# Norm tiles spread over the first stage, attention's first products ahead of it, and the causal band multiplied into the exponentials by Pool

**Profile.** One profiled execution on the slowest core, in us unless ns is written; L12 is line 12 of the kernel. 1 busy time (PEld: TensorE's weight loads), 2 busy tenths in 40 slices (PEclk: granted clock), 3 DMA queues, 4 the chain that ended last, 5 costly groups with the idle time before them and its releaser, 6 DMA issues.

```text
span 1281.9 us, 24918 instructions; the slowest of 8 cores (1275.1 to 1281.9 us)
## 1 busy us (share of the span) xinstructions
PE 1189.5 (93%) x7488; PEld 611.4 (48%) x7488; DVE 723.8 (56%) x1436; ACT 602.9 (47%) x1387; POOL 78.6 (6%) x121
## 2 busy tenths in 40 slices
PE   3888999999689999999999999899999999999698
PEld 1334445555356666655555555444444444444343
DVE  2899226666846666666666776634333333345465
ACT  2776337767635555555566555433312212135422
POOL 1000000100010000000000000300011210000011
PEclk9888999999889999999999999999999999999799
DMA  8785003410023100033102533560237671043023
GB/s 205 164 192 138 2 1 51 74 35 29 32 50 64 30 10 14 14 52 58 34 19 53 128 91 81 63 59 1 34 29 95 66 70 34 1 148 115 34 116 131
DMA packets 73521, 83.84 MB, mean 65 GB/s; under 512 B 34320, under 2 KB 59152, under 8 KB 73392
## 3 DMA queue, kind: packets, MB, share of 16 engines
q0 software_dynamic: 53472, 42.51, 21.9%
q1 hardware_dynamic: 19920, 39.73, 10.1%
HBM read 95.30 MB, written 16.84 MB: 87 GB/s over the span
## 4 chain that ended last, share of the span: by engine, by line
PE 73%; DVE 10%; issue 6%; ACT 5%; DMA 3%; DVEq 1%; ACTq 0%; SPq 0%; POOL 0%; POOLq 0%
PE bank L461 23%; PE bank L879 9%; PE bank L840 6%; PE bank L921 4%; PE bank L874 4%; PE bank L509 2%; PE bank L690 2%; PE bank L872 2%; PE bank L476 2%; PE bank L893 2%; PE bank L652 2%; PE bank L712 2%; DMA xt<-xs 2%; PE bank L502 2%; PE bank L503 2%
## 5 line engine op out<-in xcount | busy, mean ns | idle before, releaser
L461 PE MATMUL bank<-wbuf,hTo 128*128 128x512 bf16 x1152 | 265.7, 380 | 1.8 <-DVE kqn L1285 1.8
L461 PEld LDWEIGHTS bank<-wbuf,hTo 128*128 128x128 bf16 x1152 | 129.3, 119 | 96.8 <-issue 3.2
L1005 ACT ACTIVATE PT<-bank 128x512 bf16<-128x512 f32 x192 | 104.3, 596 | 43.2 <-PE bank L511 42.8
L879 PE MATMUL bank<-hTo,wfc 128*128 128x512 bf16 x512 | 120.9, 379 | 0.0
L1271 DVE TENSOR_REDUCE ssq<-sqs 128x8 f32<-128x512 f32 x117 | 79.9, 683 | 65.5 <-ACT sqs L994 55.5
L1164 ACT ACTIVATE sg<-bank 128x512 f32<-128x512 f32 x64 | 38.2, 597 | 152.0 <-PE bank L879 152.0
L461 PE MATMUL bank<-wbuf,hTh 128*128 128x512 bf16 x336 | 82.1, 389 | 3.8 <-DVE ubst L1468 3.8
L840 PE MATMUL bank<-hTo,wbuf 128*128 128x512 bf16 x384 | 83.5, 379 | 1.1 <-DVE uaT L1346 0.9
L879 PEld LDWEIGHTS bank<-hTo,wfc 128*128 128x128 bf16 x512 | 50.1, 98 | 60.4
L1284 DVE TENSOR_TENSOR tr<-bank,rs 128x128 f32<-128x128 f32 x117 | 34.1, 292 | 70.8 <-ACT rs L958 60.5
L1565 DVE TENSOR_TENSOR sg<-bank,sg 128x512 f32<-128x512 f32 x32 | 22.1, 692 | 84.6 <-ACT sg L1164 84.6
(11 more groups left out here) (202 smaller groups left out, 2101.2 us busy)
## 6 DMA issues: line engine op xcount, KB each, us to landing
wbuf<-w_in POOLq DMA_DIRECT2D x26, 512.0 KB, 7.1
xt<-xs SPq DMA_DIRECT2D x16, 512.0 KB, 7.1
xr<-xs SPq DMA_DIRECT2D x16, 512.0 KB, 4.0
out<-of POOLq DMA_DIRECT2D x16, 512.0 KB, 2.9
scr<-ost SPq DMA_DIRECT2D x32, 130.0 KB, 1.8
nat<-scr SPq DMA_DIRECT2D x32, 130.0 KB, 2.8
ubst<-xs SPq DMA_DIRECT2D x8, 512.0 KB, 6.5
U<-xs SPq DMA_DIRECT2D x8, 512.0 KB, 7.0
```

The costliest lines, as they stand in the source:

```text
L461: mm = pe.matmul(m.banks[tile % 3], lhsT=m.hsrc(b.L0, 128, b.d, c), rhs=W[:, c, :], start=(c == 0), stop=(c == 7))
L879: mm = pe.matmul(B[2 * p + 1], lhsT=wt[:, goff + c, :], rhs=m.hTo[:, c, tok], start=(c == 0), stop=(c == 7))
L1005: act.activation(out=m.PT[e % 4], in_=m.banks[4 + which], func=AF.Exp, scale=0.125).then_inc(s["ex"], 1)
```

**Timings so far.**

| what | us |
|---|---|
| time, median of 3 runs | 1284.61 (1283.5 to 1449.91) |
| time of the profiled execution | 1283.52 |
| its span, slowest core | 1281.9 (cores 1275.1 to 1281.9) |
| PE busy in the span | 1189.5 (93%) |
| DVE, ACT, Pool busy | 723.8, 602.9, 78.6 |

**Reference program.**

```python
h = rmsnorm(x) * g
qA, kA, vA, zA, qB, kB, vB, aB, zB, gA, gB = split(h @ W_in)
# A: dilated causal window attention, 24 heads of 64 in groups (128,1), (512,4), (2048,16),
#    QK-norm, partial rotary; s masked to a band of 128 steps back
#    dist = blk + a - c ; in_band = (dist >= 0) & (dist <= n_steps)
#    pr = exp(where(mask, s, -inf) - m) ; o = pr @ v / sum(pr) ; groups merged by denominators
yA = (attA * silu(zA)) @ W_projA
# B: gated linear attention, 4 heads, dk 128, dv 256
yB = (rmsnorm_head(gla(qB, kB, vB, gate(aB))) * silu(zB)) @ W_projB
x = x + (sigmoid(gA) * yA + sigmoid(gB) * yB) @ W_out
x = x + (p @ W_ple) * sigmoid(rmsnorm(x) * g_ple @ W_ple_gate)
```

**Patch.**

- Ten of the 32 norm tiles (t from 22 on) go through PE, ACT and DVE later, in steps `X_STEPS`; the loads of x come ahead of the constants, the weight loads wait for the second tile of x, and the squares are written to the tile's own place. `k_proj(0)` comes before `logits(1)`.
- The key and value products of attention's block 0 and the key product of block 1 stand in GLA's steps 13 to 15, and the first turn of ACT and DVE comes ahead of the last GLA norm.
- The mask products are gone from the score steps. Pool multiplies each exponential tile, 128x512 in bf16, by a 0/1 mask, and the value products wait for Pool. Pool's loop over blocks also issues the weight loads that it issued before.
- The merge starts on a quarter of the z gates at a time. In the last stage DVE norms tile J-1 after the sums of tile J, and the gate product of tile 0 comes before the last transposes. The norm gain of that stage is loaded earlier.

```diff
+X_STEPS = ([[0, 1, 2, 3]] + [[4, 5], [6, 7]] + [[t] for t in range(8, 22)] + [[22, 23], [24, 25], [26, 27], []]
+           + [[28], [29], [30], [31], []])
...
+def x_slot(t):
+    return t % 4 if t < 28 else t % 2
...
+def x_bank(t):
+    return 6 + t % 2 if t < 22 else 2
...
-    sp.dma_start(out=m.cbf, in_=m.cbf_d).then_inc(s["const_a"], 16)
-    sp.dma_start(out=m.ngb, in_=m.ng_d).then_inc(s["const_a"], 16)
     x_load(1)
+    sp.dma_start(out=m.cbf, in_=m.cbf_d).then_inc(s["cbf_in"], 16)
+    sp.dma_start(out=m.ngb, in_=m.ng_d).then_inc(s["ngb_in"], 16)
...
-        msk = m.mask4h if b.prev_halo else m.mask4
...
-        pe.matmul(xb, lhsT=m.ident, rhs=msk, start=True, stop=False, skip_group_check=True)
-        pe.matmul(yb, lhsT=m.ident, rhs=msk, start=True, stop=False, skip_group_check=True)
         for pi in range(2):
             hp = 2 * st + pi
             for kk, kt in ((0, pkT), (1, kT)):
                 reg = slice((2 * pi + kk) * 128, (2 * pi + kk + 1) * 128)
-                end = pi == 1 and kk == 1
-                pe.matmul(xb[:, reg], lhsT=kt[0:64, hp, :], rhs=qT[0:64, hp, :], start=False, stop=end,
+                pe.matmul(xb[:, reg], lhsT=kt[0:64, hp, :], rhs=qT[0:64, hp, :], start=True, stop=True,
                           skip_group_check=True)
-                mm = pe.matmul(yb[:, reg], lhsT=kt[64:128, hp, :], rhs=qT[64:128, hp, :], start=False, stop=end,
+                mm = pe.matmul(yb[:, reg], lhsT=kt[64:128, hp, :], rhs=qT[64:128, hp, :], start=True, stop=True,
                                skip_group_check=True)
...
-        pe.wait_ge(s["ex"], e + 1)
+        pe.wait_ge(s["masked"], e + 1)
...
-            project(a, a.kt, 512, "k_mm")
+        if a is not None and i >= 2:
+            attn_project(nc, m, s, a, a.kt, 512, "k_mm")
...
-            project(a, a.vt, 1024, "v_mm")
...
-        if i == 0:
-            gla_last()
+        if a is not None and i >= 1:
+            attn_project(nc, m, s, a, a.vt, 1024, "v_mm")
...
+            attn_project(nc, m, s, a, a.qt, 0, "q_mm")
+        if i == 1:
+            gla_last()
...
+        for t in X_STEPS[21 + j] if j < 4 else ():
+            pe.wait_ge(s["ktk"], 20 + j)
+            x_transposes(t)
+        if j == 13:
+            pe.wait_ge(s["w1_in"], 96)
+            pe.wait_ge(s["qtT"], 16)
+            pe.wait_ge(s["ef"], 32)
+            attn_project(nc, m, s, ALLB[0], ALLB[0].kt, 512, "k_mm")
+        if j == 14:
+            pe.wait_ge(s["ktT"], 32)
+            attn_project(nc, m, s, ALLB[0], ALLB[0].vt, 1024, "v_mm")
+        if j == 15:
+            pe.wait_ge(s["ubT"], 14)
+            attn_project(nc, m, s, ALLB[1], ALLB[1].kt, 512, "k_mm")
...
+        if fc == 0:
+            pe.wait_ge(s["z_out"], 12 * (tg + 1))
+            pe.wait_ge(s["sz"], 44 if it == 0 else 48)
...
-    for J in range(NT + 2):
-        if J < NT:
-            out_proj(J)
+    for J in range(NT):
+        out_proj(J)
         if J >= 2:
             transposes(J - 2)
+    pe.wait_ge(s["x1"], 30)
+    ple(0)
+    transposes(14)
     pe.wait_ge(s["x1"], 32)
+    gate(0)
+    transposes(15)
     pe.wait_ge(s["xnT"], 16)
-    for J in range(NT):
+    for J in range(1, NT):
         ple(J)
         gate(J)
...
+    for i, a, b, c, e in iterations():
+        if c is not None:
+            msk = m.mask4h if c.prev_halo else m.mask4
+            for x in range(4 * c.m, 4 * c.m + 4):
+                pool.wait_ge(s["ex"], x + 1)
+                pool.tensor_tensor(out=m.PT[x % 4], in0=m.PT[x % 4], in1=msk, op=ALU.mult).then_inc(s["masked"], 1)
...
+    def normed(J):
+        col = m.ss5[:, J:J + 1]
+        v.wait_ge(s["f_root"], J + 1)
+        v.reciprocal(out=col, in_=col).then_inc(s["f_rec"], 1)
+        v.wait_ge(s["f_rec"], J + 1)
+        if J >= 2:
+            v.wait_ge(s["f_tr"], J - 1)
+        v.scalar_tensor_tensor(out=m.xn5[J % 2], in0=m.x1[J], scalar=col, in1=m.pngb, op0=ALU.mult, op1=ALU.mult).then_inc(
+            s["xm"], 1)
...
+        if J >= 1:
+            normed(J - 1)
+    v.wait_ge(s["x1"], 32)
+    normed(15)
...
-    m_prev = np.where(kp >= qp, 0.0, NEG).astype(np.float32)
-    m_cur = np.where(kp <= qp, 0.0, NEG).astype(np.float32)
-    m_halo = m_prev if hf == 1 else np.full((128, 128), NEG, np.float32)
+    m_prev = np.where(kp >= qp, 1.0, 0.0).astype(np.float32)
+    m_cur = np.where(kp <= qp, 1.0, 0.0).astype(np.float32)
+    m_halo = m_prev if hf == 1 else np.zeros((128, 128), np.float32)
```

More of the change, by code:

```diff
@@ L108 @@
 X_ORDER = [j for b in (3, 2, 1, 0) for j in range(4 * b, 4 * b + 4)] + list(range(16, 32))
+X_STEPS = ([[0, 1, 2, 3]] + [[4, 5], [6, 7]] + [[t] for t in range(8, 22)] + [[22, 23], [24, 25], [26, 27], []]
+           + [[28], [29], [30], [31], []])
+def x_slot(t):
+    return t % 4 if t < 28 else t % 2
+X_BEFORE = [max([p for p in range(t) if x_slot(p) == x_slot(t)], default=None) for t in range(32)]
+X_USES = [sum(1 for p in range(t) if x_slot(p) == x_slot(t)) for t in range(32)]
+def x_bank(t):
+    return 6 + t % 2 if t < 22 else 2
 class Memory:
@@ L233, in sbuf_gla @@
         self.qtT = [qt[:, k] for k in range(8)]
-        self.xn = [qt[:, 2 * k:2 * k + 2].rearrange("p a i t -> p (a i t)") for k in range(4)]
+        self.xn = [qt[:, 2 * k:2 * k + 2].rearrange("p a i t -> p (a i t)") for k in (2, 3)]
         late = self.alloc("late", [128, 2, 1024], BF16)
@@ L269, in xn_of @@
     def xn_of(self, t):
-        j = X_ORDER[t]
-        return self.xg[j] if j < 16 else self.xn[t % 4]
+        if t < 16:
+            return self.xg[X_ORDER[t]]
+        return self.xn[t % 2] if t < 28 else self.xg[12 + t % 4]
     def hT_of(self, t):
@@ L285, in sbuf_merge @@
         self.y1 = self.ring("yb", 2, [128, 512], F32)
+        self.merge_top = self.top
         assert self.top <= limit
@@ L308, in sbuf_final @@
                     for J in range(NT)]
-        self.xt5 = self.ring("xr", 3, [128, D], F32)
         self.o5 = self.ring("of", 2, [128, D], F32)
         self.xn5 = self.ring("xm", 2, [128, D], BF16)
+        assert self.top <= self.merge_top
+        self.top = self.merge_top
+        self.xt5 = self.ring("xr", 3, [128, D], F32)
+        self.pngb = self.alloc("pngb", [128, D], F32)
         self.junk5 = self.alloc("junk", [128, D], BF16)
         self.ss5 = self.alloc("ss", [128, NT], F32)
-        self.pngb = self.alloc("pngb", [128, D], F32)
         self.sg5 = self.xt5[0:2]
@@ L331 @@
     "v_one", "k_mm", "v_mm", "q_mm", "k_free", "v_free", "q_free", "sqk", "sqq", "ssq", "lnv", "rs", "rt1", "rt2",
-    "gtab", "rot", "tr", "kT", "qT", "scores", "ex", "pv", "pvA_out", "pvB_out", "rl", "uab", "ua_tr", "ua", "gprod",
+    "gtab", "rot", "tr", "kT", "qT", "scores", "ex", "masked", "pv", "pvA_out", "pvB_out", "rl", "uab", "ua_tr", "ua", "gprod",
     "st_out0", "st_out1", "st_out2", "nat_in0", "nat_in1", "nat_in2",
@@ L352, in sp_program @@
     sp_final(nc, m, s)
-def unit_tiles(u):
-    return range(4 + 2 * u, min(6 + 2 * u, 32))
 def sp_gla(nc, m, s):
@@ L364, in x_load @@
         j = X_ORDER[t]
-        if t >= 4:
-            sp.wait_ge(s["xn"], t - 3)
-        sp.dma_start(out=m.xt[t % 4], in_=m.xs[j * 128:(j + 1) * 128, :]).then_inc(s["x_in%d" % (t % 4)], 16)
+        if X_BEFORE[t] is not None:
+            sp.wait_ge(s["xn"], X_BEFORE[t] + 1)
+        sp.dma_start(out=m.xt[x_slot(t)], in_=m.xs[j * 128:(j + 1) * 128, :]).then_inc(s["x_in%d" % x_slot(t)], 16)
     x_load(0)
-    sp.dma_start(out=m.cbf, in_=m.cbf_d).then_inc(s["const_a"], 16)
-    sp.dma_start(out=m.ngb, in_=m.ng_d).then_inc(s["const_a"], 16)
     x_load(1)
+    sp.dma_start(out=m.cbf, in_=m.cbf_d).then_inc(s["cbf_in"], 16)
+    sp.dma_start(out=m.ngb, in_=m.ng_d).then_inc(s["ngb_in"], 16)
     x_load(2)
     x_load(3)
[L375 to L379, removed]
+    sp.dma_start(out=m.w2aug, in_=m.w2_d).then_inc(s["w2_in"], 16)
+    for t in range(4, 8):
+        x_load(t)
+    for dst, src in ((m.trif, m.trif_d), (m.gqb, m.gq_d), (m.gkb, m.gk_d), (m.gqk, m.gqk_d), (m.gnb, m.gn_d)):
         sp.dma_start(out=dst, in_=src).then_inc(s["const_b"], 16)
-    for u in range(13):
-        for t in unit_tiles(u + 1):
-            x_load(t)
+    for t in range(8, 32):
+        x_load(t)
     sp.wait_ge(s["k_ps"], 32)
@@ L423, in sp_final @@
     sp = nc.sync
[L424 to L425 removed]
+    sp.wait_ge(s["z_ps"], 48)
     sp.dma_start(out=m.pngb, in_=m.png_d).then_inc(s["png_in"], 16)
@@ L444, in hT_wait, with attn_project @@
     eng.wait_ge(s["hT"], n)
+def attn_project(nc, m, s, b, tile, col, done):
+    pe = nc.tensor
+    W = m.wbuf[b.gidx % 2][:, :, col:col + 512]
+    if tile >= 3:
+        who, count = FREED_BY[tile - 3]
+        pe.wait_ge(s[who], count)
+    for c in range(8):
+        mm = pe.matmul(m.banks[tile % 3], lhsT=m.hsrc(b.L0, 128, b.d, c), rhs=W[:, c, :], start=(c == 0), stop=(c == 7))
+    mm.then_inc(s[done], 1)
 def pe_attention(nc, m, s):
     pe = nc.tensor
[L449 to L462, removed]
     def transposes(b):
```

(161 more changed lines are left out.)

14 lines of the change are left out of this document (4 added, 10 removed).

**Effect.** Run time went up by 5.9%.

| what | before | after |
|---|---|---|
| median time, us | 1284.4 (4 runs) | 1359.55 (4 runs, 1357.63 to 1364.78) |
| slowest core's span, us | 1281.9 | 1356.1 |

The ratio is 1.0594 (95% interval 1.0556 to 1.0632): 75 us slower. The change was forecast at 1241 us. Runs in which the cores of one die ran at a lower clock are left out of every ratio here.

A forecast was written before the change was run, and what follows sets the result against it. PE was taken to bound the kernel through attention. From 1284.6 us, less 42 for mask products, plus 38 for waits on Pool, less 40 for the rest, came 1241 us, range 1203 to 1308.

The forecast's parts named there:

- the rest of the change: Everything besides the band: first stage 15 us, passage to attention 12, last stage 10, other 3; 40 us gained.
- the Pool term: Attention: value products wait for Pool's products, charged 0.8 us for each of 48 blocks, 38 us lost.
- the mask term: Attention's score steps: removing the 512-column mask products from PE was to gain 42 us.
- Pool at 0.85 us: Attention: assumed time of one Pool product; two end about 2.45 us after the scores, PE back after 1.8 to 2.3.
- The strongest other way: Attention: Pool product 1.2 us, blocks wait about 2.3 us, 110 us in all, end about 1315 us; slower had chance 0.21.
- With the clock falling in those gaps: Attention, part of the slower case: granted clock falls while PE waits on Pool, kernel ends at about 1315 us.
- Taking out all 192 mask products gives 42 us: Attention: such matmuls unmixed come every 0.219 us on PE, so removing all 192 gains 42 us.
- 15 us from the first stage: First stage: PE waits 11.1 us for norm tiles; moving ten tiles to where DVE has room gains 15 us.
- 12 from the passage to attention: Before attention: moved first products fill most of the 7.4 us band wait and waits behind, with some clock; 12 us.
- The named rows: PE waits cited by the forecast: 11.1 us for norm tiles in the first stage, 7.4 us for the band.
- 10 us from one tile of delay in the last stage: Last stage: one tile of delay removes most of a 9.8 us wait, gaining 10 us.

**Why the prediction was wrong.**

The forecast was 1241 us, 43 faster; the kernel became 75 us slower, 1284.4 to 1359.55. **The main cause is the pair of band products that Pool runs one after the other between exponentials and value products.** Each takes 1.152 us. Without any band, attention (first score to last value product) takes 433.3 us on core 4; with Pool's products 556.6. So they cost 123 us, where freeing PE from the mask products returned 27. The forecast had 38 and 42, and 40 us for the rest of the change, which gave 20: of the 119 us between forecast and result, about 85 are the Pool term, 15 the mask term and 20 the rest.

- *Pool at 0.85 us, hence 0.8 us of wait for each of 48 blocks, 38 us.* This is the step that failed. No row timed Pool on this shape; 0.85 was put slightly above VectorE's 0.692 and came out at 1.152. The wait itself was seen rightly: two products stand in series behind the first exponential, so the 0.3 us that each took longer puts off the second half of a step's value products by 0.6 us, 58 us over 96 steps, and 38 + 58 = 96 us is what the forecast would have had with 1.152; PE's listed wait is 97.2. With Pool on 128 of the 512 columns, 0.426 us a product, PE waited 10.4 us. The right shape of the estimate was "end of the second product less the return of PE", and its input wanted a bound, not a guess. What the estimate left out is the rest of the 123 us. In one score step of the changed kernel, the second half of the value products starts 1.02 us after the last of the first half, where in a run the next one starts 0.03 us behind: 0.99 us lost, of which the profile lists 0.83, since it counts from the end of a product that runs out alone. Over 152 waits at 0.16 us that is 24 us (an estimate), with the 97.2 together 121 of the 123.
- *The strongest other way: a product takes 1.2 us, each block then waits 2.3 us, 110 us in all, the end near 1315 us.* The mechanism was right and its price close, 123 for 110; the kernel ended another 45 us later, since the other terms fell short as well. It had been given too small a chance. The Trainium skill (GPSIMD Engine Reference, section 3.1) has a two-input operation on Pool at 1.96 times VectorE's in fp32; here the bf16 product took 1.152 against 0.692 us, 1.66 times. The measurement decides, but the page pointed the right way.
- *With the clock falling in those gaps.* Not in the body. It fell only in the last blocks and just behind them. That is worth at most 30.6 x 0.30 = 9 us, and 16.0 x 0.31 = 5 us before the last value product, an estimate that counts the time in which PE was busy. It rests on three stretches of the changed kernel: to 905 us, from there to 950 us, and from 905 us to the last value product (stretch, its length, busy us and instructions of PE, PEld, DVE, ACT, Pool, granted clock, DMA share, GB/s):

```profile
377.70:905.00 527.30, 424.73 (x3348) 244.09 (x3404) 298.49 (x738) 253.13 (x615) 216.41 (x197) 1.00 0.20 42
905.00:950.00 45.00, 30.62 (x185) 14.30 (x190) 12.94 (x31) 10.98 (x19) 23.05 (x24) 0.70 0.41 35
...
905.00:934.30 29.30, 16.03 (x134) 8.28 (x137) 7.15 (x21) 7.84 (x14) 13.21 (x13) 0.69 0.00 1
```

- *Taking out all 192 mask products gives 42 us.* Leaving the band out altogether gave 27.4. A score step did get 0.43 us shorter in about half of the steps, where 0.44 was counted, but only 0.1 to 0.3 in most others. About 9 us were lost so: without the mask products PE reaches a projection's bank before VectorE has read it, and the projections' loads of weights stood still for 11.1 us where they did for 2.7 with the masks (that this makes up all of the 9 isn't shown). The granted clock, 0.83 in the last 31 us of attention, took about 5 more.
- *15 us from the first stage and 12 from the passage to attention.* On core 4 1.9 us came of it; over the eight cores the first score began at 376.8 to 381.2 us before and at 370.2 to 377.7 after, the medians 7 us apart. The named rows did shrink (11.1 to 1.3 us, 7.4 to 0.9, core 7), but the first was only one of three names under which PE waited for norm tiles, and all three together fell from 28.5 to 19.8 us there and from 22.9 to 21.6 on core 4, while PE's wait for the copies of the transposed tiles rose on core 4 from 5.2 to 10.6. So the first stage stands idle on PE for as long as before: 134.4 less 97.5 is 36.9 us, 125.7 less 86.3 is 39.4. The stage is 8.7 us shorter because 11 us of PE's work were moved out of it, and 7.5 us more were won between the last GLA output and the first score, where projections were taken out; 5.7 were given back in the state rows and 8.6 in the GLA steps, where the moved work now stands and new waits on the late tiles have come (5.2 us). A wait named in a list is not a gain until what stands next in the chain has been looked at.
- *10 us from one tile of delay in the last stage.* It gave 19.9, 160.9 to 141.0 us. The wait on the norms fell from 10.2 to 1.7 (core 4), a wait of 3.5 us for ScalarE's copy of a transposed tile went, PE is 99% busy between the first output product and the first product with the per-layer input where it was 81%, and the granted clock there rose from 0.93 to 1.00. The product with the per-layer input placed before the last transposes can hide that hand-over; no run took it out alone. The forecast counted the wait on the norms and neither the hand-over nor the clock.

The whole adds up twice. By stages on core 4: -1.9 + 95.8 + 1.8 - 19.9 = +75.8. By parts: the kernel with the mask left on PE and the rest of the change kept took 1258.85 us (-25.6), the kernel before with only the band moved to Pool took 1384.21 (+99.8).

**What to carry to other kernels.**

Work taken off the engine that sets the pace is a gain only if its new place ends before that engine comes back. Write down, from the timeline, the moment at which it comes back and the moment at which the last of the new operations ends; here 0.67 us were in hand, and two products in series ended 1.9 us after the second exponential. Where the duration on the new engine isn't in a trace, measure one instruction of it first.

Split a change of several parts by run before judging it: here a gain of 26 us lay hidden under a loss of 100.

**What the runs showed of the hardware.**

- Pool's bf16 product with two SBUF inputs took 1.152 us for 512 columns (1.139 to 1.160 on another core, 192 of them) and 0.426 for 128 (median; mean 0.474, longest 0.682 on core 3): by the two, 1.9 ns a column and about 0.18 us fixed, an estimate.
- Pool and VectorE got in each other's way where their products overlapped. In a kernel with Pool's product on the first tile of each pair only, one VectorE product with two SBUF inputs began 0.05 us after Pool's and took three times its usual length (timeline, core 4):

```profile
525.50 1.16 POOL L1738 TENSOR_TENSOR PT<-PT,cbf 128x512 bf16<-128x512 bf16 x1 [1.78 <-ACT PT L1054]
525.55 1.38 DVE L1366 TENSOR_TENSOR kqn<-rt,rt 128x256 bf16<-128x256 f32 x1
```

  Over all 48 its mean was 928 ns against 426 in the kernel before, while in the changed kernel, where Pool's products fell elsewhere, it stayed at 426. PE hardly paid for it: its wait for the tiles kqn that VectorE writes is 3.9 us with Pool on the first tile only and 4.4 in the changed kernel. The row with Pool on the first tile only (count, busy us, mean ns):

```profile
L1366 DVE TENSOR_TENSOR kqn<-rt,rt 128x256 bf16<-128x256 f32 x48 | 44.5, 928 | 5.0
```

  The Trainium skill (SBUF — State Buffer, section Who interferes with whom) says that a VectorE instruction with two SBUF inputs contends with a GpSimd instruction that reads SBUF, calls the shared ports an exclusive lock, and lets the order of issue decide who blocks. This trace agrees so far: VectorE's product started second and ended at 526.93, 0.27 us after Pool's.
- The granted clock stayed at 1.00 through 527 us of attention in which PE was busy 81% of the time between short waits on Pool, and fell from there on, where fewer projections stand between the waits: to 0.70 over 45 us with PE busy 68%. In the kernel without a band it was 0.83 over the last 31 us with PE busy 81%; in the kernel before, 1.00 over the same work with PE busy 80%:

```profile
811.00:840.40 29.40, 23.43 (x238) 12.53 (x242) 14.53 (x40) 12.28 (x27) 10.15 (x12) 1.00 0.86 87
```

  What sets these apart was not found.
